# Homes for weight pairs and T4 tiles, the order of the row splits, the wait for the end's loads, and the number of first matmuls on zeros

### What is the reference?

```python
h = rms_norm(x, g_pre)
proj = jnp.einsum('bsd,dc->bsc', h, w_in)
rq, rk, rv, rg, aq, ak, av, ag = jnp.split(proj, bounds, axis=-1)
ret = retention(rq, rk, rv) * jax.nn.silu(rg)          # running state over chunks of 128 rows
att = swa_sink_attention(aq, ak, av, sinks) * jax.nn.silu(ag)   # window 128
out = jnp.einsum('bsc,cd->bsd', jnp.concatenate([ret, att], axis=-1), w_out)
x = x + rms_norm(out, g_post)
```

### Which lines change?

The third weight pair (j = 2) is kept in `kv_sb[:, 1]` and `s1_sb`, not in the shared home, and T4 is loaded and made in four tiles with homes of their own, three of them at once. Loads have a semaphore each. The plain units run in the order v, v, k, k, and the row splits x_low(3) and h_low stand further ahead in the lists. VectorE waits for the last loads (residual rows and g_post) just before `finish`, not before the group statistics. TensorE does 17 first matmuls on zeros, not 10.

```diff
 
 
 PLAIN_CHUNKS = [OWN + 1, OWN]
-PLAIN_UNITS = [("k", 0), ("v", 0), ("v", 1), ("k", 1)]
+PLAIN_UNITS = [("v", 0), ("v", 1), ("k", 0), ("k", 1)]
 
 
 def plain_unit(kind, i):
...
 
 FIRST_ROWS = [i for i, (at, _) in enumerate(EARLY_LOADS) if at[0] == "x"][:4]
 
-WARM_UPS = 10
+WARM_UPS = 17
 
 
 PIECES = [("w", 2, 2), ("w", 2, 3), ("x", 2), ("n", 1), ("n", 2)]
...
         p_t = flat(biased[:, :, :]).rearrange("p (e h n) -> p e h n", e=2, n=P)
 
 
-        t_pair = flat(biased[:, :, :])
-        t_late = flat(score[:, :, :])[:, 0:SEC]
+        kept_pair, kept_late = flat(biased[:, :, :]), flat(score[:, :, :])[:, 0:SEC]
+        t_pair = [flat(kv_sb[:, 1, :, :]) if j == 2 else kept_pair for j in range(HALF_KT)]
+        t_late = [s1_sb[:, :] if j == 2 else kept_late for j in range(HALF_KT)]
+        t_k = [kept_pair[:, 0:SEC], kept_pair[:, SEC:DM], kept_late, kept_pair[:, 0:SEC]]
 
 
         a1, a2 = stage[:, A_STAGE, 0:SEC], stage[:, A_STAGE, SEC:DM]
...
             if g == 0:
                 return unit_done, OWN_UNITS
             if g < X_SLOTS:
-                return unit_done, OWN_UNITS + (2 if g < 3 else 4)
+                return unit_done, OWN_UNITS + (3 if g < 3 else 4)
             return product_done, g - X_SLOTS + 1
 
 
...
             def load_t(j):
                 if j == 0:
                     sp.wait_ge(split_lo, nth_split(("w", 1, 1)))
-                else:
-                    sp.wait_ge(t_lo, 2 * j)
-                sp.dma_start(t_pair, w_pairs[j, :, :]).then_inc(t_pair_in, 16)
-                sp.dma_start(t_late, w_late[j, :, :]).then_inc(t_late_in, 16)
-
-            def load_t4(m):
-                if m == 0:
+                elif j == 2:
+                    sp.wait_ge(split_lo, nth_split(("w", 6, 3)))
+                else:
+                    sp.wait_ge(t_lo, 2 if j == 1 else 4)
+                sp.dma_start(t_pair[j], w_pairs[j, :, :]).then_inc(t_pair_in[j], 16)
+                sp.dma_start(t_late[j], w_late[j, :, :]).then_inc(t_late_in[j], 16)
+
+            def load_t4(j):
+                if j < 3:
                     sp.wait_ge(t_lo, 2 * HALF_KT)
                 else:
-                    sp.wait_ge(t4_lo, m)
-                sp.dma_start(t_pair, w_k_late[m, :, :]).then_inc(t_k_in, 16)
+                    sp.wait_ge(t4_lo, 1)
+                sp.dma_start(t_k[j], w_k_late[j, :, :]).then_inc(t_k_in[j], 16)
 
             def load_rows(n):
                 sp.wait_ge(squared, n - OWN if n > 6 else 4 - OWN + 1)
...
             load_rows(6)
             load_a1(0)
             load_a2(0)
-            load_t4(0)
+            for j in range(3):
+                load_t4(j)
             load_rows(7)
+            load_t4(3)
             load_rows(8)
             load_a1(1)
             load_rows(9)
-            load_t4(1)
             load_b1(1)
             for s in range(PAIRS):
                 if s + 1 < PAIRS:
...
             def plain(kind, i):
                 e = PLAIN_UNITS.index((kind, i))
                 pe.wait_ge(*evacuated(len(BANKED) - 4 + e))
-                if kind == PLAIN_UNITS[2 * i][0]:
+                if kind == "v":
                     pe.wait_ge(split_lo, nth_split((("x", 3), ("h", 2))[i]))
                 project(plain_bank(kind, i), RK if kind == "k" else RV, partial(plain_part, i), range(KT), SEC, True,
                         True).then_inc(unit_done, 1)
...
             def spread_rho(s):
                 pe.wait_ge(diag_made, s + 1)
                 if s == 0:
-                    pe.wait_ge(v_kept, 1)
+                    pe.wait_ge(v_kept, 2)
                 else:
                     pe.wait_ge(a2_scaled, s)
                 if s >= 5:
...
 
             def bank_ready(p, s):
                 if p == "P1":
-                    pe.wait_ge(*((ka_kept, s) if s else (k_kept, 1)))
+                    pe.wait_ge(*((ka_kept, s) if s else (v_kept, 1)))
                 elif p == "P5":
-                    pe.wait_ge(*((kb_kept, s) if s else (v_kept, 2)))
+                    pe.wait_ge(*((kb_kept, s) if s else (k_kept, 1)))
                 elif p == "P2":
                     pe.wait_ge(*((va_kept, s) if s else (k_kept, 2)))
                 elif p == "P6":
...
                 elif p == "P6":
                     pe.wait_ge(t_lo, 2 * HALF_KT)
                 elif p == "P4":
-                    pe.wait_ge(t4_lo, 2)
+                    pe.wait_ge(t4_lo, HALF_KT)
 
             def product(g):
                 p, s = PRODUCTS[g]
...
             turn(4)
             own_unit(6, 0)
             own_unit(6, 1)
+            plain("v", 0)
+            turn(5)
+            plain("v", 1)
+            turn(6)
             plain("k", 0)
-            turn(5)
-            plain("v", 0)
-            turn(6)
-            plain("v", 1)
             spread_rho(0)
+            plain("k", 1)
             plain_state(0)
-            plain("k", 1)
             product(0)
             plain_state(1)
             for s in range(PAIRS):
...
 
                     act.wait_ge(unit_done, unit(1, 2))
                 nc.scalar.copy(w_sb[:, T1_SLOT:T3_SLOT + 1:T3_SLOT - T1_SLOT, 0, j, :],
-                               t_pair.rearrange("p (e c) -> p e c", e=2)).then_inc(t_hi, 1)
+                               t_pair[j].rearrange("p (e c) -> p e c", e=2)).then_inc(t_hi, 1)
                 act.wait_ge(t2_made, j + 1)
-                nc.scalar.copy(w_sb[:, T2_SLOT, 0, j, :], t_late).then_inc(t_hi, 1)
-
-            def t4_high(m):
-                act.wait_ge(t4_made, m + 1)
+                nc.scalar.copy(w_sb[:, T2_SLOT, 0, j, :], t_late[j]).then_inc(t_hi, 1)
+
+            def t4_high(j):
+                act.wait_ge(t4_made, j + 1)
                 act.wait_ge(unit_done, plain_unit("v", 1))
-                nc.scalar.copy(w_sb[:, T4_SLOT, 0, 2 * m:2 * m + 2, :],
-                               t_pair.rearrange("p (k c) -> p k c", k=2)).then_inc(t4_hi, 1)
+                nc.scalar.copy(w_sb[:, T4_SLOT, 0, j, :], t_k[j]).then_inc(t4_hi, 1)
 
             def w_out_high(i):
                 half, c, kp = OUT_PIECES[i]
...
                 n = PLAIN_CHUNKS[i]
                 act.wait_ge(unit_done, plain_unit("v", i))
                 act.wait_ge(rs_ready, n + 1)
+
+                act.wait_ge(t_lo, 6)
                 nc.scalar.activation(v_sb[:, i, :], plain_bank("v", i)[:, :], ACT.Copy,
                                      scale=rs[:, n:n + 1]).then_inc(v_kept, 1)
 
...
                         att_high(2)
                     if (b, t) == (4, 1):
                         t_high(0)
-                    if (b, t) == (5, 1):
-                        t_high(2)
             x_high(3)
             x_square(4)
+            t_high(2)
             h_high()
+            x_square(5)
+            keep_v(0)
             t_high(3)
-            x_square(5)
             x_square(6)
-            keep_v(0)
+            keep_v(1)
+            for j in range(3):
+                t4_high(j)
             left_high("P1", 0)
             left_high("P5", 0)
             left_high("P6", 0)
-            keep_v(1)
-            t4_high(0)
             x_square(7)
             left_high("P2", 0)
             left_high("P7", 0)
+            t4_high(3)
+            scale_p1(0)
             x_square(8)
-            scale_p1(0)
-            t4_high(1)
             left_high("P1", 1)
             x_square(9)
             for s in range(PAIRS):
...
             def t_make(j):
-                k1, v1 = t_pair[:, 0:SEC], t_pair[:, SEC:DM]
+                k1, v1, v2 = t_pair[j][:, 0:SEC], t_pair[j][:, SEC:DM], t_late[j]
...
-            def t4_make(m):
-                dve.wait_ge(t_k_in, 16 * (m + 1))
+            def t4_make(j):
+                raw = t_k[j]
+                dve.wait_ge(t_k_in[j], 16)
                 dve.wait_ge(t_lo, 2 * HALF_KT)
-                raw = t_pair.rearrange("p (k c) -> p k c", k=2)
-                for i in range(2):
-                    j = 2 * m + i
-                    last = nc.vector.scalar_tensor_tensor(out=raw[:, i, :], in0=raw[:, i, :],
-                                                          scalar=gain[:, HALF_KT + j:HALF_KT + j + 1],
-                                                          in1=w_sb[:, T2_SLOT, 0, j, :], op0=ALU.mult, op1=ALU.subtract)
-                last.then_inc(t4_begun, 1)
-                dve.wait_ge(t4_begun, m + 1)
-                nc.vector.tensor_tensor(raw, raw, w_sb[:, T2_SLOT, 1, 2 * m:2 * m + 2, :],
-                                        ALU.subtract).then_inc(t4_made, 1)
+                nc.vector.scalar_tensor_tensor(out=raw, in0=raw, scalar=gain[:, HALF_KT + j:HALF_KT + j + 1],
+                                               in1=w_sb[:, T2_SLOT, 0, j, :], op0=ALU.mult,
+                                               op1=ALU.subtract).then_inc(t4_begun, 1)
+                dve.wait_ge(t4_begun, j + 1)
+                nc.vector.tensor_tensor(raw, raw, w_sb[:, T2_SLOT, 1, j, :], ALU.subtract).then_inc(t4_made, 1)
...
```

(54 more changed lines are left out.)

### What does the profiler show before the change?

How to read it: one execution, slowest core, us unless ns; L and a number is a source line. 1 busy time by engine, 2 the same in 40 slices (tenths; PEclk the granted TensorE clock), 3 DMA queues, 4 the chain that set the end, 5 groups by cost and what they waited for, 6 DMA issues and landing times.

```text
span 317.7 us, 4754 instructions; the slowest of 8 cores (314.0 to 317.7 us)
## 1 busy us (share of the span) xinstructions
PE 289.4 (91%) x1411; PEld 240.3 (76%) x1411; DVE 196.6 (62%) x397; ACT 142.9 (45%) x297; POOL 12.2 (4%) x25
## 2 busy tenths in 40 slices
PE   5999999999929998859999999999999999994892
PEld 5688877888818886647888887888888887893781
DVE  1787688799478446467468458638647728443543
ACT  3768699774254026046337227425314605240021
POOL 0000000000000000000000000000000000001100
PEclk9799999999978999959999999999999999999699
DMA  6999879749634503433133114111103034325003
GB/s 160 278 331 337 296 238 310 238 120 279 194 117 138 195 0 101 165 92 142 35 114 117 36 56 157 54 33 52 50 33 99 2 132 138 130 74 190 2 0 132
DMA packets 15432, 42.62 MB, mean 134 GB/s; under 512 B 1968, under 2 KB 3120, under 8 KB 15408
## 3 DMA queue, kind: packets, MB, share of 16 engines
q1 hardware_dynamic: 14688, 41.79, 41.0%
q10 hardware_dynamic: 720, 0.53, 0.5%
HBM read 41.27 MB, written 1.05 MB: 133 GB/s over the span
## 4 chain that ended last, share of the span: by engine, by line
PE 68%; DMA 10%; DVE 7%; ACT 6%; issue 5%; ACTq 1%; DVEq 0%; SPq 0%; POOL 0%; POOLq 0%
PE proj L772 32%; PE proj L651 16%; PE proj L876 6%; PE proj L678 3%; PE ps_state L711 3%; DMA stage<-x_rows 3%; DMA stage<-x_turned 3%; PE proj L819 2%; DMA score<-w_late 2%; DMA stage<-g_post 2%; DMA biased<-w_k_late 2%; DVE w_sb L1280 1%; PE ps_pair L651 1%; DVE w_sb L1341 1%; PE ps_pair L788 1%
## 5 line engine op out<-in xcount | busy, mean ns | idle before, releaser
L772 PE MATMUL proj<-w_sb,x_sb 128*128 128x512 f32 x504 | 124.2, 400 | 5.8 <-DVE x_sb L1424 4.7
L772 PEld LDWEIGHTS proj<-w_sb,x_sb 128*128 128x128 f32 x504 | 94.0, 191 | 26.6 <-issue 7.5
L651 PE MATMUL proj<-w_sb,x_sb 128*128 128x512 f32 (+1 forms) x384 | 87.3, 386 | 6.0 <-DVE x_sb L1273 6.0
L651 PEld LDWEIGHTS proj<-w_sb,x_sb 128*128 128x128 f32 x384 | 69.7, 193 | 20.1 <-issue 6.6
L1424 DVE TENSOR_TENSOR x_sb<-stage,x_sb 128x512 fp32r<-128x512 f32 x30 | 20.6, 685 | 31.5 <-ACT x_sb L1072 31.5
L1072 ACT CAST x_sb<-stage 128x512 fp32r<-128x512 f32 x30 | 18.6, 622 | 31.3 <-PE proj L772 22.8
L630 POOL TENSOR_TENSOR rs<-zs,minus_half 128x1 f32<-128x1 f32 x16 | 8.8, 549 | 199.8 <-DVE zs L1356 199.8
L1280 DVE SCALAR_TENSOR_TENSOR w_sb<-stage,gain,w_sb 128x512 fp32r<-128x512 f32 x20 | 13.9, 748 | 2.6 <-ACT w_sb L999 2.6
L678 PE MATMUL proj<-w_sb,x_sb 128*128 128x512 f32 x48 | 13.2, 430 | 2.3 <-ACT x_sb L1139 2.1
L990 ACT ACTIVATE stage<-stage 128x1024 f32<-128x1024 f32 x13 | 13.8, 1065 | 3.2 <-DMA stage<-x_rows 3.1
L711 PEld LDWEIGHTS ps_state<-kv_sb 128*128 128x128 f32 x112 | 13.6, 191 | 2.1 <-issue 1.6
(11 more groups left out here) (159 smaller groups left out, 347.4 us busy)
## 6 DMA issues: line engine op xcount, KB each, us to landing
stage<-x_rows SPq DMA_DIRECT2D x16, 512.0 KB, 4.7
stage<-x_turned SPq DMA_DIRECT2D x24, 256.0 KB, 2.6
stage<-w_blocks SPq DMA_DIRECT2D x10, 512.0 KB, 6.0
kv_sb<-w_blocks SPq DMA_DIRECT2D x8, 512.0 KB, 6.1
biased<-w_pairs SPq DMA_DIRECT2D x4, 512.0 KB, 4.5
stage<-w_out_att SPq DMA_DIRECT2D x4, 512.0 KB, 3.9
stage<-w_out_ret SPq DMA_DIRECT2D x4, 512.0 KB, 3.5
kv_sb<-x_rows SPq DMA_DIRECT2D x2, 512.0 KB, 11.1
```

Source lines behind the costliest of these rows:

```text
L651: mm = nc.tensor.matmul(bank[:, 0:width], rows(xp, k), w_part(b, wp, k), start=(first and k == ks[0] and xp + wp == 0), stop=(last and k = ...
L772: mm = nc.tensor.matmul(bank[:, :], left(g, xp)[:, k, :], w_sb[:, RIGHT_SLOT[p], wp, k, :], start=(p in ("P1", "P5", "P2") and k == 0 and ...
```

### How long did it take before?

| what | value |
|---|---|
| time, median of 3 runs | 319.22 us (318.72 to 319.37) |
| the profiled execution's own time | 319.5 us |
| its span on the slowest core (core 5) | 317.7 us (cores 314.0 to 317.7) |
| busy: TensorE, VectorE, ScalarE, GpSimd | 91%, 62%, 45%, 4% |
| matmul busy, 86 to 102 us | 9.97 of 16 us, granted clock 0.79 |
| matmul busy, 102 to 114 us | 12.00 of 12 us, granted clock 1.00 |
| matmul busy, 114 to 136 us | 18.45 of 22 us, granted clock 1.00 |
| matmul busy, 136 to 147 us | 8.04 of 11 us, granted clock 0.69 |
| matmul busy, 167 to 275 us | 107.56 of 108 us, granted clock 1.00 |
| TensorE idle ahead of the first turn of the retention part, 289.7 us | 5.24 us |
| one load of 128x1024 rows (stage<-x_rows), issue to landing | 4.7 us |

### What was predicted before the run?

TensorE was taken as busy for 91% of the span, leaving its holes and the slow matmuls behind them to win. Gains of 7.1 + 7.5 + 0.7 = 15.3 us gave 303.9 us, range 300.8 to 308.5.

### What happened to the run time?

The edit saved 4.1% of the run time.

The changed kernel takes 305.98 us (median of 4 runs, 305.71 to 306.81) against 319.13 us (318.72 to 319.37) for the kernel before: 13.15 us less, a ratio of 0.9594 with a 95% interval of 0.9572 to 0.9615. Predicted were 303.9 us, which is 15.2 us less than these 319.13 us (the terms of its sum make 15.3 us), with a range of 300.8 to 308.5. The profiled execution took 305.79 us, its slowest core (core 7) 304.0 us, where before it was core 5 with 317.7 us. Over the eight cores of the two profiled executions the mean span fell by 14.9 us (316.1 to 301.2), the slowest by 13.7 us.

The account below looks back on a forecast made before the run.

Parts of the forecast that it names:

- The first hole: TensorE's 6.03 us wait before the plain chunks: split first and third pair's own home save 6.0 plus 2.1, 8.1 us.
- The second hole: TensorE's 4.74 us wait ahead of P7: mostly stays, with two new short waits (keep_k(1), p1_scaled) costing about 1 us more.
- the middle: Plain chunks through P7: 8.1 us gained before the plain chunks less 1.0 us for new short waits, 7.1 us.
- The end: Group statistics no longer wait for g_post: TensorE's 5.2 us hole and some 2.3 us of slow matmuls go, 7.5 us.
- The start: First 42 matmuls, 10.93 us: more warm-ups close the hole ahead of them, 0.7 of a possible 0.9 us gained.
- The way to a slower kernel: VectorE's new order and late ScalarE work open over 15 us of mid-kernel holes, about 321 us; chance of slower 0.02.

### Why was the prediction right in its direction and 2 us too hopeful?

The kernel became 13.15 us faster, where 15.2 us were forecast. The main cause is that two waits of TensorE were taken away, each with the slow matmuls behind it (granted clock 0.79 in the 16 us around the first): the 6.03 us ahead of the plain chunks' projection and the 5.24 us ahead of the turn of the retention outputs. In the traces the first is worth 8.4 us and the second 7.7 us.

**The first hole, forecast 8.1 us: right.** Work that TensorE needed (the row split of the plain chunks) stood in VectorE's list behind a weight pair that waited for its buffer. After the change 72 matmuls run without a break there, and the gain is 8.4 us. Both parts are needed. With the old order of the row splits put back the kernel took 311.59 us against 306.06 us on the same chip, with 2.77 us of hole and slow matmuls behind it. With the third pair put back into the shared buffer it took 314.23 us, no less than the 312.86 us, on the same chip, of the kernel before with the end's change alone: the hole closed where it was and opened one unit later, with 7.18 us. The prediction argued only over the first place; it didn't say that the fourth pair would otherwise have become the wait. What T4's own homes and the order v, v, k, k of the plain units are worth by themselves wasn't measured.

**The second hole, forecast mostly to stay and to cost 1.0 us more: mechanism right, one term missing.** That ScalarE's order (last T4 tile, scaling of P1, square of chunk 8, load of chunk 9, its square, keep_p16, the copy that P7 waits for) would hold P7 is what the trace shows: ScalarE waits 4.18 us for the rows of chunk 9 with keep_p16 behind it. With the scaling and the square moved ahead of the T4 tile, the kernel took 303.75 us, on a chip where the kernel before took 320.71 us, and the holes of 1.05 and 2.14 us were gone. The sizes came out otherwise than forecast. The hole ahead of P7 more than halved, from 4.74 to 2.14 us, and the matmuls behind it lost their slow stretch (24 in 5.92 us in place of 7.79). Three short waits took up what the hole lost: 2.00 us for keep_k(1), where 1.20 us had stood, 1.05 us for the scaled P1, and 0.66 us ahead of a turn, which wasn't forecast. Together the holes up to P7 are 5.85 us after and 5.94 us before. Up to P4 the stage lost 0.3 us, not 1.0; the 1.0 us were put down with no row of the trace behind them. But the prediction stopped at P7. Ahead of P4 the next load of rows leaves a hole of 2.44 us (before the change 0.58), which the faster matmuls of P7 and P1 pay for, and behind it the slowest core does 12 matmuls in 4.58 us in place of 3.00: 1.6 us lost. This is the step that came out too high: "the middle gives 7.1 us". From the first turn to P3 it gave 6.0 + 0.5 = 6.5 us.

That the lost 1.6 us are the clock's and not the wait's is seen between cores of one execution. The matmuls of P4, after, on core 0 and then on core 7, the slowest:

```profile
139.00 3.01 PE L777 MATMUL proj<-w_sb,x_sb 128*128 128x512 f32 x12 [2.37 <-ACT tok L1102]
```

```profile
139.18 4.58 PE L777 MATMUL proj<-w_sb,x_sb 128*128 128x512 f32 x12 [2.44 <-ACT tok L1102]
```

They start within 0.2 us of each other behind nearly equal holes; core 7 alone goes on at the lower clock (granted clock 0.84 from 139 to 150 us, 1.00 in the 13 us ahead), and its span is 304.0 us against 302.3. The Trainium skill, page "TensorE: Matmul & The Clock Gate", Part 1, says that "the default state is throttled, and activity releases the throttle", and its table of states gives 1.2 GHz after idling and 2.4 GHz when busy. The traces agree in so far as every stretch of slow matmuls named here starts behind a hole; the two rows above show that such a hole need not be followed by one.

**The end, forecast 7.5 us: right.** Statistics that VectorE could have begun at 285 us waited for g_post until 291 us, 6.09 us in all (the 5.86 us of the forecast is the time of the load). Before the change, VectorE and then the matmuls behind it:

```profile
291.02 0.89 DVE L1546 BATCH_NORM_STATS2 bn<-ps_pair 128x6 f32<-128x128 f32 x4 [6.09 <-DMA stage<-g_post]
```

```profile
294.90 1.09 PE L831 MATMUL ps_turn<-cst,gates 128*128 128x128 f32 x4 [5.24 <-DVE gates L1566]
295.64 4.93 PE L876 MATMUL proj<-w_sb,aq_s 128*128 128x512 f32 x12
```

Moving that one wait gave 7.7 us in the trace, and alone in the kernel before 7.8 us (312.86 against 320.71). The forecast put 2.3 us of it down to slow matmuls, by a row of 7.31 us for 24; that row gives only 1.6 us against the 5.74 us of 24 elsewhere. The size is right all the same: the turn and the 12 matmuls behind the hole take 1.09 and 4.93 us before, 0.60 and 2.99 us after, 2.4 us together.

**The start, forecast 0.7 us by closing the gap ahead of the first operand: a like size measured, by luck, as the reason is wrong.** In the two traces the first turn comes 0.5 us later on the slowest core, not earlier. The gap ahead of the first operand is closed, but the next one opens: TensorE now waits 1.38 us for a ScalarE copy that itself waited 3.06 us for its load.

```profile
10.91 3.05 PE L683 MATMUL proj<-w_sb,x_sb 128*128 128x512 f32 x10 [1.38 <-ACT x_sb L1145]
```

With ten first matmuls in place of seventeen the kernel took 307.01 us (306.19 to 308.38) against 306.06 (305.98 to 306.31) on the same chip, while its first turn came 0.4 us earlier (27.66 against 28.04 us, median core). The two contradict the reason that was given. Where the 0.95 us arise isn't shown; the traces differ most in how many cores run P4 slowly, three of eight with ten and two with seventeen in this pair.

**The sum.** Forecast 7.1 + 7.5 + 0.7 = 15.3 us; in the trace 6.5 + 7.7 - 0.5 = 13.7 us between the spans, 13.15 us between the medians. What is missing is the slow stretch at P4 and the gain at the start. The mean core, which mostly doesn't pay at P4, gained 14.9 us (316.1 to 301.2): much of the shortfall is that of the one slowest core.

The way to a slower kernel (new holes of over 15 us in the middle) didn't come about: the four new or remaining holes that end between 117 and 139 us add up to 7.6 us, where three before, between 124 and 147 us, had 6.5 us.

### What carries over to other kernels?

With engines that run their lists in order, look behind every wait of a list for work that others need, and move that work ahead of it; then look for the next wait in the same list, since without a buffer of its own the next load takes over as the wait (7.18 us in place of 6.03 when the third pair had no home of its own). The Trainium skill, page "TensorE: Matmul & The Clock Gate", section "Architectural detail: the array is 16× 32×32, not 1× 128×128", says that ScalarE and VectorE keep strict order in their queues; the trace agrees, with the statistics held 6 us by a wait for data that they don't read. Price a hole of TensorE with the slow matmuls behind it, 1.6 to 2.5 us each here where the clock fell, and follow a chain of loads to the place where it has no further effect, not only to the first wait that it sets.

### What did the runs show of the hardware that was not expected?

Equal holes don't have equal prices. After the change all eight cores wait 2.0 us ahead of the matmuls of the plain state (keep_k(1)). On cores 0, 1, 2 and 7 the 12 matmuls of P5 behind it take 3.00 us, on cores 3 to 6 they take 4.14 to 4.59 us (granted clock of core 3 from 117 to 128 us 0.84, in the 13 us ahead 1.00). On these four cores it cost nothing: they had no 1.05 us wait for p1_scaled behind it and reached P7 between 128.6 and 130.7 us, no later than the others (129.4 to 130.8 us). The timeline of core 3:

```profile
117.90 4.59 PE L777 MATMUL proj<-w_sb,x_sb 128*128 128x512 f32 x12
122.47 5.73 PE L777 MATMUL proj<-w_sb,x_sb 128*128 128x512 f32 x24
```

So a slow stretch cost nothing here where a wait stood behind it that it could fill. At P4 nothing stood behind it, and the time of the whole program, set by the slowest of eight cores, paid for the one core whose clock fell there: the other seven do the 12 matmuls of P4 in 2.99 to 3.02 us, core 7 in 4.58 us.
